# Joint attention: the mixed map is turned ahead of the value products and the second scores

## The chip, the cores and the metric

One core of a Trainium2 chip. The metric is the device time of one execution in microseconds, as the median of several runs. The profile is of one execution of its own, so every duration quoted from it is of that run.

## The reference

Two transformer blocks on 1024 tokens of width 1024 follow one another. The first has two attention mixers, a cross attention to a memory, and a routed layer of 32 experts; the second has four mixers, gates and a gated MLP. The change touches only the two attention mixers of the first block, which the kernel runs as one:

```python
# differential attention, 8 heads, for a block of 128 queries
sc1 = q1 @ k1.T * scale - slope * dist ;  sc2 = q2 @ k2.T * scale - slope * dist
a   = softmax(causal(sc1)) - lam * softmax(causal(sc2))      # the mixed map
o   = a @ v ;  o = o * rsqrt(mean(o*o) + eps) * gain
# latent attention, 8 heads, for the same block
p   = softmax(causal(q @ k.T * scale))                       # the latent map
o   = p @ v
```

Heads have 64 value columns each in both mixers. The half heads of the differential attention have 32 query and key columns, those of the latent one 96.

## The kernel before, in words

`twin_attention` (L1490) computes both attentions together, head by head, in 8 x 8 = 64 items n; n // 8 is the head, and n % 8 picks one block of 128 queries from `ORDER` (0, 7, 1, 6, 2, 5, 3, 4) for the differential map, and block 7 - ORDER for the latent one. Being causal, a map of block t has (t+1) x 128 keys. So item 0 of a head has a differential map of 128 columns and a latent one of 1024, item 1 of 1024 and 128, item 2 of 256 and 896, item 3 of 896 and 256, and so on; the sum is nine blocks of 128 x 128 in every item, of which 36 of a head are differential ones.

An item goes through these operations:

- `score(n, m)` (L1595, matmuls at L1608): TensorE makes first scores (m = 0), second scores (m = 1) and latent scores (m = 2) in four shared PSUM banks. A score waits until VectorE has read the score that lay in its bank before (L1603). The latent one is three passes over split operands.
- `shift(n, m)` (L1663, L1679): VectorE moves the scores to SBUF, adds the distance bias or the causal mask and takes the row's extreme into `least`.
- `exponentials(n, m)` (L1728, L1734): ScalarE exponentiates in place and sums the row.
- `weigh(n)` (L1683): VectorE takes a reciprocal (L1687), a factor (L1689), and adds the second map, so scaled, to the first (L1692): the mixed map. It is done in step n+1.
- `turn_probs(kind, n)` (L1612, L1620): TensorE transposes a map in blocks of 128 x 128 into one of two PSUM banks `turned`, up to four blocks a piece. The mixed map of item n is turned in step n+2, the latent one in step n+1. The turn waits for the map (L1614), and each piece for the copy of the piece two turns before it (L1618). Where that one was a head's output rows, it waits for VectorE's scaling of them.
- `copy_turned(kind, n)` (L1739, L1745): ScalarE copies a piece into one of nine SBUF slots; the slot must have been read by earlier value products (L1744). A mixed map of two pieces takes slots that the value products of the same step free.
- `multiply(r, half)` (L1623, L1634): TensorE multiplies the turned maps of items 2r and 2r+1 by the values, four terms in the first half and five in the second, each term for both attentions; in step n this is pair (n-4)//2.
- Once a head `copy_out` (L1748), `turn_rows` (L1638, steps 4 and 6) and `scale_rows` (L1696, L1705) turn the outputs back to rows and normalise them.

Every engine has its steps written out by hand, n from 0 to 70, in one fixed order; nothing is reordered at run time. The order in which pieces alternate between the two `turned` banks is listed in `order_of_turns` (L1539): mixed, rows, latent in each step. VectorE's order in a step is shift first, shift second, weigh(n-1), output rows, shift latent (L1714). ScalarE's is copy mixed(n-2), exponential of the first, copy of the outputs, copy latent(n-1), exponentials of the second and the latent map (L1758). SP loads the rows of the next head but one when the latent scores of an earlier head are done (L1579), and POOL splits the latent rows of the next head into two parts, two casts and two subtractions (L1588, L1590), once they have landed.

Of the kernel before, what the change touches and what calls it, by code (L numbers as in the profile page):

```python
# [1489 lines left out]
def twin_attention(k, heads, vd, vm, mix, spare):  # L1490
# [7 lines left out]
    N, MAPS, SLOTS_SB = DIFF_HEADS * ST, 3, 9  # L1498
    ORDER = (0, 7, 1, 6, 2, 5, 3, 4)
    PER_PAIR = 6  # L1500
    with k.phase() as ctx:
# [19 lines left out]
        def tile_of(kind, n):  # L1521
            return ORDER[n % ST] if kind == "diff" else ST - 1 - ORDER[n % ST]
# [13 lines left out]
        def cols_of(t):  # L1536
            return slice(ORDER.index(t) * P, ORDER.index(t) * P + P)
# [12 lines left out]
        def freed(item):  # L1550
            kind, p = bank_user_before[item]
            return (scaled, p + 1) if kind == "rows" else (copied, p + 1)
# [5 lines left out]
        def width(kind, n):  # L1558
            return (tile_of(kind, n) + 1) * P

        def scores_of(n, m):
            at = ((1, 0, 2), (0, 2, 0))[n % 2][m] * HALF
            return score_banks[:, at:at + width("diff" if m < 2 else "latent", n)]

        def score_before(n, m):
            return score_of(n, m) - (((3, 2, 4), (2, 2, 2))[n % 2][m])

        def pieces_of(kind, n):
            return range(first_piece[kind, n], last_piece[kind, n] + 1)

        def score_of(n, m):

            return 3 * n + m

        @block.sync
        def _(sp):
            load(sp, 1)
            for h in range(2, DIFF_HEADS):
                sp.wait_ge(products, score_of((h - 2) * ST + ST - 1, 2) + 1)  # L1579
                load(sp, h)  # L1580
# [12 lines left out]
        @block.tensor  # L1593
        def _(pe):
            def score(n, m):  # L1595
                h, b = n // ST, n // ST % 2
                kind, rows = ("diff", 3 * DIFF_HALF) if m < 2 else ("latent", MLA_QK)
                parts = ((dq[b][m], dk[b][m]),) if m < 2 else ((lq[b][0], lk[b][0]), (lq[b][0], lk[b][1]), (lq[b][1], lk[b][0]))
                t, s = tile_of(kind, n), score_of(n, m)
                pe.wait_ge(k.heads_in[b], 16 * TWIN_LOADS * (h // 2 + 1))  # L1600
                if m == 2:
                    pe.wait_ge(*((latent_lows, 2 * h) if h else (first_lows, 2)))
                if score_before(n, m) >= 0:  # L1603
                    pe.wait_ge(shifted, score_before(n, m) + 1)
                for i, (q, keys) in enumerate(parts):
                    for at in range(0, width(kind, n), HALF):
                        to = min(at + HALF, width(kind, n))
                        last = nc.tensor.matmul(scores_of(n, m)[:, at:to], q[0:rows, t * P:(t + 1) * P],  # L1608
                                                keys[0:rows, at:to], start=(i == 0), stop=(i == len(parts) - 1))
                last.then_inc(products, 1)  # L1610

            def turn_probs(kind, n):  # L1612
                source = first_map[n % MAPS] if kind == "diff" else latent_map[n % 2]
                pe.wait_ge(mixed if kind == "diff" else latent_exps, n + 1)  # L1614
                for p in pieces_of(kind, n):
                    _, _, start, end = pieces[p]
                    if ("piece", p) in bank_user_before:
                        pe.wait_ge(*freed(("piece", p)))  # L1618
                    for c in range(start, end):
                        last = nc.tensor.transpose(turned[bank_of["piece", p]][:, c - start, :], source[:, c * P:(c + 1) * P], k.ident[:])  # L1620
                    last.then_inc(turns, 1)

            def multiply(r, half):  # L1623
                h, n = r // 4, 2 * r
                a, b = ORDER[n % ST], ORDER[n % ST + 1]
                if half == 0 and r % 2 == 0 and h:
                    pe.wait_ge(out_copied, 2 * h - 1 + r % 4 // 2)
                pe.wait_ge(copied, last_piece["diff", n + 1] + 1)
                terms = [(b, c) for c in range(4)] if half == 0 else [(b, c) for c in range(4, b + 1)] + [(a, c) for c in range(a + 1)]
                for t, c in terms:  # L1630
                    for m, (kind, V) in enumerate((("diff", vd), ("latent", vm))):
                        own = n if (kind == "diff") == (t == a) else n + 1
                        p = first_piece[kind, own] + c // 4
                        last = nc.tensor.matmul(out_ps[m * HD:(m + 1) * HD, cols_of(t)], V[:, c, h * HD:(h + 1) * HD],  # L1634
                                                turned_sb[p % SLOTS_SB][:, c % 4, :], start=(c == 0), stop=(c == t))
                last.then_inc(values, 1)

            def turn_rows(h, a):  # L1638
                pe.wait_ge(out_copied, 2 * h + 2)
                pe.wait_ge(*freed(("rows", 2 * h + a)))  # L1640
                for t in range(4):
                    last = nc.tensor.transpose(turned[bank_of["rows", 2 * h + a]][:, t, :], out_sb[:, cols_of(4 * a + t)], k.ident[:])
                last.then_inc(row_turns, 1)

            for n in range(STEPS):
                if n < N:
                    score(n, 0)
                if 4 <= n <= N + 3:
                    multiply((n - 4) // 2, n % 2)
                if n < N:  # L1650
                    score(n, 1)
                if 2 <= n <= N + 1:
                    turn_probs("diff", n - 2)
                if n in row_step:
                    turn_rows(*row_step[n])
                if n < N:
                    score(n, 2)
                if 1 <= n <= N:
                    turn_probs("latent", n - 1)
# [67 lines left out]
        def _(act):  # L1727
# [11 lines left out]
            def copy_turned(kind, n):  # L1739
                for p in pieces_of(kind, n):  # L1740
                    _, _, start, end = pieces[p]
                    act.wait_ge(turns, p + 1)
                    if p >= SLOTS_SB:
                        act.wait_ge(values, slot_freed(p))  # L1744
                    nc.scalar.activation(turned_sb[p % SLOTS_SB][:, 0:end - start, :], turned[bank_of["piece", p]][:, 0:end - start, :],  # L1745
                                         ACT.Copy).then_inc(copied, 1)
# [3703 lines left out]
```

## Time and profile before

| | us |
|---|---|
| median of 3 runs | 3126.14 |
| lowest, highest | 3122.52, 3129.31 |
| profiled execution | 3133.14 |
| its span | 3131.3 |
| TensorE busy in the span | 2922.7 (93%) |
| VectorE busy | 1982.9 (63%) |
| ScalarE busy | 1575.5 (50%) |
| GpSimd busy | 560.6 (18%) |

PE is TensorE's matmul, PEld its weight load, DVE VectorE, ACT ScalarE, POOL GpSimd, SP the engine that issues most DMAs. Matmuls are pipelined, so that the listed durations of neighbours overlap: what a group takes of the engine's time is read from its start to the start of the next one. Records of the same kind in a row are merged in the timeline ("x8"). Some matmul records can be missing, so a count may fall short. "[0.56 <-DVE twin_least L1679]" behind a row says that the engine was idle for 0.56 us before it, and which result ended that. The core's tile names are those of the code, buffer numbers left out; a tile can carry the name of another that has the same place in memory (`mix_h_low` and `mix_h_high` hold the query and key rows, `fr_w` is four of the nine slots).

### The profile page before, as it was taken

Reading aid. Unit: us, or ns where it says so; the run is one execution under the profiler, and the core shown is the slowest. Engines: PE = TensorE matmul, PEld = TensorE weight load, DVE = VectorE, ACT = ScalarE, POOL = GpSimd, SP = SyncE. Lnnn points to the kernel's source line nnn. Section 1 sums busy time; section 2 is a strip of 40 time slices with the busy share of each in tenths; the row PEclk is TensorE's granted clock in tenths of the full one; section 3 lists DMA queues with packets and bytes.
Section 4 is the critical chain, followed back from the end, with each engine's and each line's share of the span. In section 5 each row is a group of like instructions: output and inputs, shape, how many; then the busy total and the mean of one; then the engine's idle time right before and its main releaser. Section 6 shows DMA issues by size and latency. Waiting matters only on the chain. (4 is left out here: it accounts for less than half of the span.)

```text
span 3131.3 us, 40927 instructions
## 1 busy us (share of the span) xinstructions
PE 2922.7 (93%) x14977; PEld 2394.9 (76%) x14977; DVE 1982.9 (63%) x2874; ACT 1575.5 (50%) x2518; POOL 560.6 (18%) x452
## 2 busy tenths in 40 slices
PE   8998998998969999969999999989899899999999
PEld 6765776776858878868777888777787678888887
DVE  5437887424678888873543445575576676666685
ACT  5326888533458888854521444444443433232443
POOL 0001110000233333320412101123200032222000
PEclk9998999999979999989999999999999999999999
DMA  3334231221178888772354545577664133333643
GB/s 115 95 123 121 62 92 44 79 80 44 75 262 289 300 285 297 259 228 97 104 167 141 131 135 154 154 242 223 217 212 141 66 109 107 101 101 115 245 152 115
DMA packets 304555, 475.72 MB, mean 152 GB/s; under 512 B 48675, under 2 KB 196202, under 8 KB 291814
## 3 DMA queue, kind: packets, MB, share of 16 engines
q1 hardware_dynamic: 279718, 427.70, 42.9%
q10 hardware_dynamic: 9088, 28.58, 2.4%
q0 software_dynamic: 15552, 16.82, 1.9%
q8 instruction: 122, 2.00, 0.3%
q14 instruction: 75, 0.61, 0.1%
HBM read 410.55 MB, written 125.87 MB: 171 GB/s over the span
## 5 line engine op out<-in xcount | busy, mean ns | idle before, releaser
L2924 DVE TENSOR_TENSOR moe_wgu_low<-moe_raw,moe_wgu_high 128x2048 fp32r<-128x2048 f32 x94 | 211.2, 2289 | 47.3 <-ACT moe_wgu_high L2861 45.2
L239 PE MATMUL ga_gate<-second_h_high,ga_ws_high 128*128 128x512 f32 x448 | 189.0, 422 | 16.5 <-DVE ga_ws_low L4325 12.2
L2861 ACT ACTIVATE moe_wgu_high<-moe_raw 128x2048 fp32r<-128x2048 f32 x92 | 171.2, 1909 | 20.2 <-ACT moe_y L2870 20.2
L241 PE MATMUL ga_gate<-second_h_high,ga_ws_low 128*128 128x512 f32 x448 | 178.8, 399 | 0.0
L240 PE MATMUL ga_gate<-second_h_low,ga_ws_high 128*128 128x512 f32 x448 | 178.3, 398 | 0.0
L3032 POOL DMA_INDIRECT moe_rows<-scratch_ffn_rows,slot_of_block x47 | 110.5, 2350 | 223.6 <-PE moe_turned L2814 155.5
L239 PE MATMUL up_bank<-second_h_high,up_w_high 128*128 128x512 f32 x352 | 138.8, 394 | 10.8 <-DVE up_w_low L3642 7.5
L239 PE MATMUL pr_acc<-second_h_high,pr_ws_high 128*128 128x512 f32 x336 | 137.6, 409 | 4.9 <-DVE pr_stage L3359 4.1
L240 PE MATMUL up_bank<-second_h_low,up_w_high 128*128 128x512 f32 x352 | 138.3, 393 | 0.0
L241 PE MATMUL up_bank<-second_h_high,up_w_low 128*128 128x512 f32 x352 | 138.2, 393 | 0.0
L240 PE MATMUL pr_acc<-second_h_low,pr_ws_high 128*128 128x512 f32 x336 | 131.8, 392 | 0.0
L241 PE MATMUL pr_acc<-second_h_high,pr_ws_low 128*128 128x512 f32 x336 | 131.8, 392 | 0.0
L3684 DVE TENSOR_TENSOR X<-X,up_bank 128x512 f32<-128x512 f32 x132 | 90.6, 687 | 63.2 <-PE up_bank L241 60.1
L4351 DVE TENSOR_TENSOR ga_stage<-ga_stage,ga_gate 128x512 f32<-128x512 f32 x96 | 65.9, 686 | 97.8 <-PE ga_gate L241 58.7
L239 PE MATMUL down_acc<-second_h_high 128*128 128x512 f32 x300 | 116.7, 389 | 0.0
L240 PE MATMUL down_acc<-second_h_low,second_h_high 128*128 128x512 f32 x300 | 116.7, 389 | 0.0
L241 PE MATMUL down_acc<-second_h_high,second_h_low 128*128 128x512 f32 x300 | 116.7, 389 | 0.0
L2880 ACT ACTIVATE moe_down_ws_high<-moe_raw_down 128x1024 fp32r<-128x1024 f32 x94 | 99.7, 1062 | 31.4 <-PE moe_down L241 31.4
L239 PEld LDWEIGHTS ga_gate<-second_h_high,ga_ws_high 128*128 128x128 f32 x448 | 86.6, 193 | 33.7 <-DVE ga_ws_low L4325 14.0
L2935 DVE TENSOR_TENSOR moe_down_ws_low<-moe_raw_down,moe_down_ws_high 128x1024 fp32r<-128x1024 f32 x94 | 110.7, 1219 | 1.8 <-ACT moe_down_ws_high L2880 1.7
L3765 POOL TENSOR_TENSOR up_sum<-up_raw 128x512 f32<-128x512 f32 x21 | 28.0, 1331 | 430.9 <-DVE up_sum L3642 256.4
L239 PE MATMUL up_bank<-up_t_high,up_w_high 128*128 128x512 f32 x264 | 102.8, 389 | 1.6 <-DVE up_w_low L3642 1.6
(691 smaller groups left out, 8697.1 us busy)
## 6 DMA issues: line engine op xcount, KB each, us to landing
moe_raw<-in_w_expert_gate_dram SPq DMA_DIRECT2D x32, 1024.0 KB, 4.9
moe_raw<-in_w_expert_up_dram SPq DMA_DIRECT2D x32, 1024.0 KB, 6.8
moe_raw_down<-in_w_expert_down_dram SPq DMA_DIRECT2D x32, 1024.0 KB, 7.4
scratch_gates<-ga_stage SPq DMA_DIRECT2D x96, 256.0 KB, 3.1
scratch_expert_rows<-moe_y ACTq DMA_DIRECT2D x46, 512.0 KB, 4.9
ga_w<-in_w_in_dram SPq DMA_DIRECT2D x92, 256.0 KB, 3.7
scratch_hidden<-X SPq DMA_DIRECT2D x77, 256.0 KB, 2.2
down_rows<-scratch_hidden SPq DMA_DIRECT2D x73, 256.0 KB, 3.1
```

The lines of the kernel that those rows point to most:

```text
L239: nc.tensor.matmul(out, w[0], x[0], start=start, stop=False)
L240: nc.tensor.matmul(out, w[0], x[1], start=False, stop=False)
L241: return nc.tensor.matmul(out, w[1], x[0], start=False, stop=stop)
L2861: nc.scalar.activation(wgu[i % 2][0][:, :, m, :], raw[(2 * i + m) % RAW][:].rearrange("p (c n) -> p c n", n=FF), ACT.Copy).then_inc(up_hig ...
L2880: nc.scalar.activation(w_down[0][:, c * D:(c + 1) * D], raw_down[i % RAW_DOWN][:, c * D:(c + 1) * D], ACT.Copy).then_inc(down_highs, 1)
L2924: nc.vector.tensor_tensor(wgu[i % 2][1][:, :, m, :], raw[(2 * i + m) % RAW][:].rearrange("p (c n) -> p c n", n=FF), wgu[i % 2][0][:, :, m, ...
L2935: nc.vector.tensor_tensor(w_down[1][:, c * D:(c + 1) * D], raw_down[i % RAW_DOWN][:, c * D:(c + 1) * D], w_down[0][:, c * D:(c + 1) * D], ...
L3032: k.nc.gpsimd.indirect_dma_start(out=rows[i % 2][:], out_offset=None, in_=k.scratch["ffn_rows"], in_offset=bass.IndirectOffsetOnAxis(ap=sl ...
L3684: nc.vector.tensor_tensor(out, x, bank_at(f, bank_i), ALU.add).then_inc(combos, 1)
L3765: nc.gpsimd.tensor_tensor(sums[0][:, :, :], block_of(f, 2), block_of(f, 3), ALU.add).then_inc(w_sums, 1)
L4351: nc.vector.tensor_tensor(stage[t][:], prior[:], bank[:], ALU.add).then_inc(added, 1)
```

## The change

In TensorE's list of a step, the turn of the mixed map of two steps ago moves from behind the second scores to directly behind the first scores. The other lists, the order of the banks and all waits stay as they are.

```diff
@@ -1645,12 +1645,12 @@
             for n in range(STEPS):
                 if n < N:
                     score(n, 0)
+                if 2 <= n <= N + 1:
+                    turn_probs("diff", n - 2)
                 if 4 <= n <= N + 3:
                     multiply((n - 4) // 2, n % 2)
                 if n < N:
                     score(n, 1)
-                if 2 <= n <= N + 1:
-                    turn_probs("diff", n - 2)
                 if n in row_step:
                     turn_rows(*row_step[n])
                 if n < N:
```

## Rows read from the trace of the kernel before

**Rows 1.** By stretch: length; busy PE, PEld, DVE, ACT, POOL (instructions); PEclk, DMA share, GB/s.

```profile
255.00:536.00 281.00, 257.24 (x2272) 208.94 (x2272) 231.87 (x610) 236.67 (x594) 50.72 (x28) 0.96 0.26 60
372.00:408.00 36.00, 33.63 (x309) 27.43 (x305) 31.54 (x81) 31.00 (x78) 10.01 (x6) 1.00 0.28 67
271.00:275.00 4.00, 1.23 (x4) 1.07 (x5) 3.75 (x6) 1.14 (x2) 3.92 (x3) 0.58 0.00 0
```

**Rows 2.** Who waited for whom in the stage 255 to 536 us; in total, times, longest.

```profile
ACT twin_latent L1734 <- DVE twin_least L1679: 24.8, 24, 3.2
DVE twin_second L1679 <- PE twin_scores L1608: 20.1, 34, 0.9
PE twin_scores L1608 <- DVE twin_least L1679: 12.8, 16, 3.4
...
DVE twin_factor L1687 <- ACT twin_second L1734: 8.2, 16, 1.0
```

**Rows 3.** Timeline of TensorE: start us, duration us, what, idle before and its releaser.

```profile
373.62 1.04 PE L1620 MATMUL twin_turned<-ident,twin_first 128*128 128x128 f32 x8
374.42 0.36 PE L1608 MATMUL twin_scores<-mix_h_low 96*128 96x256 f32 x1
...
396.86 0.32 PE L1634 MATMUL twin_out<-twin_pt,vd 128*64 128x128 f32 x1
...
398.10 0.73 PE L1608 MATMUL twin_scores<-mix_h_high 96*128 96x512 f32 x2
...
400.88 0.36 PE L1608 MATMUL twin_scores<-mix_h_high 96*128 96x256 f32 x1
401.17 0.32 PE L1634 MATMUL twin_out<-twin_pt,vd 128*64 128x128 f32 x1
...
402.19 0.39 PE L1608 MATMUL twin_scores<-mix_h_high 96*128 96x256 f32 x1
...
403.84 0.65 PE L1608 MATMUL twin_scores<-mix_h_high 96*128 96x512 f32 x2
...
406.29 0.65 PE L1608 MATMUL twin_scores<-mix_h_high 96*128 96x512 f32 x2 [0.56 <-DVE twin_least L1679]
```

**Rows 4.** Timeline of VectorE, a filling step and the middle of the stage.

```profile
269.75 2.87 DVE L1692 SCALAR_TENSOR_TENSOR twin_first<-twin_second,twin_factor,twin_first 128x1024 f32<-128x1024 f32 x1
...
371.90 1.08 DVE L1679 CUSTOM_DVE_ANT_0 twin_latent<-twin_scores,causal 128x896 f32<-128x896 f32 x1
...
398.88 1.23 DVE L1679 CUSTOM_DVE_ANT_0 twin_second<-twin_scores,dist 128x1024 f32<-128x1024 f32 x1 [0.43 <-PE twin_scores L1608]
...
400.02 0.16 DVE L1687 RECIPROCAL twin_factor<-twin_sums 128x1 f32<-128x1 f32 x1
...
403.34 0.16 DVE L1687 RECIPROCAL twin_factor<-twin_sums 128x1 f32<-128x1 f32 x1 [0.29 <-ACT twin_second L1734]
...
403.85 1.28 DVE L1692 SCALAR_TENSOR_TENSOR twin_first<-twin_second,twin_factor,twin_first 128x1024 f32<-128x1024 f32 x1
405.05 1.09 DVE L1679 CUSTOM_DVE_ANT_0 twin_latent<-twin_scores,causal 128x896 f32<-128x896 f32 x1
...
408.59 1.17 DVE L1692 SCALAR_TENSOR_TENSOR twin_first<-twin_second,twin_factor,twin_first 128x256 f32<-128x256 f32 x1
...
412.43 1.15 DVE L1692 SCALAR_TENSOR_TENSOR twin_first<-twin_second,twin_factor,twin_first 128x896 f32<-128x896 f32 x1
...
413.80 0.69 DVE L1705 TENSOR_TENSOR X<-twin_turned,twin_inverse 128x512 f32<-128x512 f32 x1
```

**Rows 5.** Timeline of ScalarE, a copy out of a turned bank.

```profile
409.89 0.60 ACT L1745 ACTIVATE fr_w<-twin_turned 128x512 f32<-128x512 f32 x1
```

**Rows 6.** Timeline of POOL, splitting the next head's latent rows.

```profile
269.18 2.35 POOL L1590 TENSOR_TENSOR mix_h_low<-mix_h_low 96x1024 fp32r<-96x1024 f32 x1
...
404.61 1.42 POOL L1588 CAST mix_h_low<-mix_h_low 96x1024 fp32r<-96x1024 f32 x1 [25.75 <-DMA mix_h_high<-scratch_qk]
...
409.55 2.44 POOL L1590 TENSOR_TENSOR mix_h_low<-mix_h_low 96x1024 fp32r<-96x1024 f32 x1
```

## The prediction, made before the changed kernel was run

> **What bounds the kernel now.** One function changes, the joint attention, so I read first where it stands and how full its engines are. It runs from 255 to 536 us of a span of 3131.3 us [rows 1]. In a middle stretch TensorE is busy 33.6 us of 36, ScalarE 31.0 and VectorE 31.5, at a granted clock of 1.00 [rows 1]. No engine has much to spare, and none is simply full: the three pass work round in a ring. The period shows it. The same shift (128x896, the latent one of step 2 of a head; steps are counted 0 to 7 within a head) starts at 371.90 and at 405.05 [rows 4]: 33.15 us per head of eight steps. Time is gained or lost only if this period changes.
>
> The waits [rows 2] say which hand-overs are late: ScalarE for the latent shift (24.8 us), VectorE for the second scores (20.1 us in 34 waits), TensorE for the latent shift that frees its banks (12.8 us in 16 waits, two per head, one of them 3.4 us while the stage fills). VectorE waits for the second scores' exponentials, 8.2 us. Nowhere does the list have TensorE waiting for the mixed map: the products and second scores that stand in front of the turn cover it.
>
> The timeline gives the order of one step. In step 2, TensorE starts the first scores at 400.88, the value products at 401.17, and the second scores at 402.19, with the turn of the mixed map behind them [rows 3]. VectorE often starts on the second scores the moment they end: in step 1 they end at 398.10+0.73 = 398.83, and the shift starts at 398.88 [rows 3, 4]. In step 3 the second scores have to wait 0.56 us, until 406.29, for the bank that the latent shift frees [rows 3]. The mixed map of step 1, which step 3 turns, is ready only at 403.85+1.28 = 405.13 [rows 4].
>
> **The change, part by part.** It adds and removes no instruction, no byte and no DMA. On TensorE it moves 64 turns (36 blocks per head) past the value products and the second scores. Neither the SP nor the POOL queue is touched. Loads and POOL work follow the latent scores of an earlier head, and move with them.
>
> (1) The turn carries its wait for the mixed map forward, and the value products and second scores now stand behind that wait. This closes a new ring: mixed map of step n-2, turn, value products, second scores of n, their shift, the mixing of n-1, and so on. Per head, by rows:
> - turns: eight blocks are issued in 374.42-373.62 = 0.80 us [rows 3], 0.10 each: 36 are 3.7 us.
> - value products: the half of four terms 402.19-401.17 = 1.02, that of five 398.10-396.86 = 1.24 [rows 3]; four of each, 9.0 us.
> - second scores, to their end: 0.73 us for 1024 keys, 0.39 for 256, 0.65 for 896 [rows 3]; the eight widths of a head sum to 4.1.
> - shift of the second scores, until the reciprocal: 400.02-398.88 = 1.14 for 1024 keys [rows 4]; eight widths, 5.4.
> - reciprocal and factor: 403.85-403.34 = 0.51 [rows 4], eight times 4.1.
> - mixing: 1.28 for 1024 keys, 1.15 for 896, 1.17 for 256 [rows 4]; eight widths, 7.2.
> - hand-overs: 0.04 us from scores' end (398.83) to shift, and some 0.10 from VectorE to TensorE (latent shift over at 406.14, scores at 406.29) [rows 3, 4]; eight times both, 1.1.
>
> The sum is 34.6 us per head, already more than 33.15. It was no ring before, because the mixed map was needed only after the second scores.
>
> (2) Three places stretch it. The step before 1 has the widest latent scores (1024 keys, three passes), so TensorE reaches the turn of step 1 some 0.6 us after the map is ready. In steps 5 and 7 the bank of the turn was used last by the head's output rows, two turns earlier, and is free only when VectorE has scaled them. In step 4 the mixing ends at 412.43+1.15 = 413.58 and that scaling at 413.80+0.69 = 414.49 [rows 4]: the turn of step 5 loses the 0.9 us between. That of step 7 loses 0.6, since no reciprocals stand in between there. Ring and stretches make 34.6+2.1 = 36.7 us, 3.55 more than now. Followed step by step, the second scores come later by 0.05 to 1.1 us in each step, and nothing gives it back.
>
> (3) What hides what. In even steps the turn also needs ScalarE's copy of the previous latent map out of the bank. It is turned just before; only the first scores, some 0.3 us, now lie between. A copy of 512 columns takes 0.60 us and may have ScalarE's exponential in front [rows 5]. I cost this at nothing, for the mixed map comes later still by my steps (at step 4 by 0.2 us, at step 0 by 0.1). Without that cover, each 0.1 us by which a copy is late costs 0.1. On ScalarE the copy of a mixed map with two pieces still waits for the value products of its own step to free the slots. So the turn's coming first gains it nothing.
>
> (4) POOL. It splits the next head's latent rows in a fixed place of the head: from the first cast at 404.61 to the last subtraction, which starts at 409.55 and takes 2.44 [rows 6]. In the filling steps, mixing that takes 1.28 us took 2.87, beside a POOL subtraction from 269.18 to 271.53 [rows 4, 6]: it started only when that was over. The shifts next to it (1.09 at 405.05) are untouched. In the new order the mixing of step 1 comes 0.8 us later against POOL, just as the first cast begins, and that of step 2 by 1.7 us, into the second subtraction. The price for each of six heads lies between -0.15 us (POOL is the one held up, and mixing of 256 keys no longer takes 1.17) and +1.75 (both wait). Which comes first at step 1 hangs on 0.2 us of a DMA's landing, so I take half of the span, 5 us in all.
>
> The Trainium skill ("SBUF — State Buffer", Who interferes with whom) says the port pair of the two engines is an exclusive lock for the whole instruction, also for a VectorE operation with two SBUF inputs against a GpSimd operation that reads SBUF. The 2.87 us of the trace agree. By it the upper of my two ends would hold whenever POOL is first.
>
> (5) Ends of the stage. The first value products come in step 4, the last scores in step 63: 7.5 heads run in the ring. While it fills, the turn of step 3 gets out of the way of that step's latent scores, which gives some 1 us; in the drain the last products wait for copies that come 0.4 us later.
>
> Sum: 7.5 x 3.55 = 26.6, less 0.6, plus 5: **31 us slower**. The profiled execution took 3133.1 us, 7 above the median of the three runs (3126.1, from 3122.5 to 3129.3), so it would come out near 3164, and the median at 3157. A change under 0.2% (6 us) can't be told from none.
>
> **The rivals.**
> - *The turn fills the hole (faster).* In steps 3 and 5 TensorE stands before the second scores, 0.63 us each ([rows 2], without the longest: 9.4 us in 15 waits). If the mixed map were there in time, the turn would be done in that hole: 1.27 us per head, 10 us in all, 3116. It decides at the point where the mixed map precedes the end of the first scores; in step 3 it comes at 405.13 against 404.49 [rows 3, 4]. That speaks against it. 6%.
> - *Slack swallows it (no change).* VectorE is idle 4.5 us of 36 [rows 1], and its waits for an exponential, 8.2 us in 16 [rows 2], could absorb a late shift. But the ring of part 1 doesn't go through those waits. Within 6 us, 5%.
> - *Half of it.* If the stretches of part 2 are covered and POOL costs nothing, the period is 34.6: 1.45 x 7.5 = 11, 3137. 12%.
> - *Both POOL collisions in every head, or the copies late as well*: 27+11 = 38 and up to 47: 3164 to 3173. 14%.
> - *TensorE's clock falls.* In the stage it is 1.00, and in the filling stretch from 271 to 275 us, with 1.23 us of PE work in 4, 0.58 [rows 1]. The new waits are 0.4 to 0.9 us long, and today's 0.56 [rows 3] leave the clock alone. If it fell to the lower of its levels, TensorE's 16.8 us of the ring would up to double, 126 us in all: 3280; if in every other head, 3217. 3%.
>
> The Trainium skill ("TensorE: Matmul & The Clock Gate", Part 4) says that transposes don't count for the clock as other matmuls do; that is what could bring this rival about, with wait and turn now back to back. In this trace eight transposes in a row after the 0.56 us hole went at full clock, which does not bear it out.
>
> **How the numbers follow.** The forecast (27 to 37 us, by POOL's part) has 60%. The five rivals take 40. With 89% in cases over 6 us the change is slower; 5% the same, 6% faster. The range runs from half of it to late copies, 3136 to 3173; it leaves out the faster case, the unchanged one and the clock.
>
> **What would show it.** In the profile of the changed kernel: the period between two 128x896 latent shifts 36.5 to 38.5 us instead of 33.15; a new wait of TensorE's turn or its weight load for VectorE's mixing (L1692), some 0.1 to 1 us long, in most steps; waits of VectorE for the second scores up from 20 to over 35 us; waits of TensorE for the latent shift nearly gone; the turn of steps 5 and 7 released by VectorE L1705; mixing of 256 or 1024 keys longer where it meets POOL. It is wrong if the period stays within 0.8 us of 33.15, or if TensorE's new waits are put down to ScalarE's copies.

## The result and the profile after

The changed kernel takes **3169.05 us** (median of four runs, 3164.26 to 3179.48) against 3127.72 us for the kernel before. One of the four runs behind that 3127.72 took 6322.98 us; without it the median is the 3126.14 of the table. The ratio of the runs is 1.0133, 95% interval 1.0113 to 1.0153: some 42 us slower. The profiled execution took 3170.65 us, its span 3168.9. That is 37.6 us more span than before.

The loss is in the joint attention. Its last work, the scaling of the last output rows, in the changed kernel and in the one before:

```profile
577.45 1.29 DVE L1705 TENSOR_TENSOR X<-twin_turned,twin_inverse 128x512 f32<-128x512 f32 x2
```

```profile
535.09 1.29 DVE L1705 TENSOR_TENSOR X<-twin_turned,twin_inverse 128x512 f32<-128x512 f32 x2
```

The stage ends 42.4 us later, and what follows it took 4.8 us less in this profile than in the one of before. The last 128x896 latent shift of the stage starts at 542.83 us against 504.52, while the first one, while the stage fills, starts at 272.63 against 272.54. So 38.2 us lie in seven heads, 5.46 us each, and the other 4.1 in the half head behind. The waits of the stage, after (in total, times, longest), to be held against [rows 2]:

```profile
DVE twin_second L1679 <- PE twin_scores L1608: 71.4, 62, 2.3
PEld twin_turned L1620 <- DVE twin_first L1692: 55.1, 48, 2.7
PE twin_turned L1620 <- DVE twin_first L1692: 27.3, 34, 2.3
...
PE twin_turned L1620 <- DVE X L1705: 10.9, 12, 1.2
...
PE twin_turned L1620 <- ACT twin_pt L1745: 4.9, 3, 1.6
PE twin_turned L1620 <- ACT fr_w L1745: 4.8, 4, 1.6
...
DVE twin_factor L1687 <- ACT twin_second L1734: 0.7, 2, 0.6
...
PE twin_scores L1608 <- DVE twin_least L1679: 0.6, 1, 0.6
```

TensorE's turn now waits for VectorE's mixing (L1692), where nothing of the kind stood before: 55.1 us in 48 waits of its weight load. The 27.3 us in 34 waits of its matmul are mostly the same waits, seen from the other row of one turn (at 387.08 below one turn has both), so the two aren't added: 48 of the 64 turns wait. VectorE waits for the second scores 71.4 us, not 20.1. The wait of the second scores for their bank has gone from 12.8 us to 0.6, and that of the reciprocal for an exponential from 8.2 to 0.7. ScalarE's copies as releasers of the turn come to 9.7 us in seven waits. Nothing was saved that the new wait doesn't cost several times over.

One place in the timeline of the changed kernel, steps 3 and 4 of a head, all engines, and the latent shift of the next head (start us, duration us, what):

```profile
385.66 1.36 DVE L1692 SCALAR_TENSOR_TENSOR twin_first<-twin_second,twin_factor,twin_first 128x1024 f32<-128x1024 f32 x1
...
386.02 3.24 POOL L1590 TENSOR_TENSOR mix_h_low<-mix_h_low 96x1024 fp32r<-96x1024 f32 x1
...
386.95 1.08 DVE L1679 CUSTOM_DVE_ANT_0 twin_latent<-twin_scores,causal 128x896 f32<-128x896 f32 x1
...
387.08 0.86 PEld L1620 LDWEIGHTS twin_turned<-ident,twin_first 128*128 128x128 f32 x8 [0.93 <-DVE twin_first L1692]
387.08 1.10 PE L1620 MATMUL twin_turned<-ident,twin_first 128*128 128x128 f32 x8 [0.56 <-DVE twin_first L1692]
...
388.11 0.32 PE L1634 MATMUL twin_out<-twin_pt,vd 128*64 128x128 f32 x1
...
389.35 0.67 PE L1608 MATMUL twin_scores<-mix_h_high 96*128 96x512 f32 x2
...
390.06 1.09 DVE L1679 CUSTOM_DVE_ANT_0 twin_second<-twin_scores,dist 128x896 f32<-128x896 f32 x1 [1.01 <-PE twin_scores L1608]
...
390.32 2.38 POOL L1590 TENSOR_TENSOR mix_h_low<-mix_h_low 96x1024 fp32r<-96x1024 f32 x1
...
391.58 1.40 DVE L1692 SCALAR_TENSOR_TENSOR twin_first<-twin_second,twin_factor,twin_first 128x256 f32<-128x256 f32 x1
...
393.04 0.44 PE L1620 MATMUL twin_turned<-ident,twin_first 128*128 128x128 f32 x2 [1.64 <-ACT twin_pt L1745]
...
425.57 1.08 DVE L1679 CUSTOM_DVE_ANT_0 twin_latent<-twin_scores,causal 128x896 f32<-128x896 f32 x1
```

Mixing ends at 385.66+1.36 = 387.02, and the turn starts at 387.08 after 0.56 us of idleness; products at 388.11, second scores at 389.35, their shift at 390.06 after VectorE has stood still for 1.01 us. That is the ring of part 1, link by link. The period in this head is 425.57-386.95 = 38.62 us; the first is 36.2, the other six are 39.0 on average, above the 36.5 to 38.5 that I had named as the sign. The mixing of 256 keys, 1.17 us in [rows 4], takes 1.40 here, beside POOL's subtraction that began at 390.32. The turn of step 4 waits 1.64 us; the profile puts it down to ScalarE's copy, but the mixing ends at 392.98, just ahead of the turn.

TensorE's clock after that wait, in the changed kernel (stretch: length; busy PE, PEld, DVE, ACT, POOL; PEclk, DMA share, GB/s):

```profile
391.50:393.00 1.50, 0.00 (x0) 0.00 (x0) 1.46 (x3) 1.50 (x6) 1.20 (x1) 1.00 0.00 0
394.00:396.00 2.00, 2.00 (x17) 1.72 (x14) 0.97 (x5) 1.36 (x6) 0.00 (x0) 0.67 0.00 0
396.00:398.00 2.00, 2.00 (x9) 1.81 (x8) 1.97 (x5) 0.00 (x0) 0.00 (x0) 0.50 0.00 0
398.00:400.00 2.00, 2.00 (x24) 1.79 (x25) 1.75 (x5) 1.84 (x5) 0.00 (x0) 0.97 0.00 0
```

After the wait the granted clock falls from 1.00 to 0.50, the lower of its two levels, for some 3.5 us. Four of the seven heads show that; before, the clock was 1.00 in the middle of the stage.

### The profile page after: what moved, and what is told of

Read it like the earlier page. It is cut to its first block and busy times, and to the rows that moved or that the text cites. A ratio compares the mean times of both kernels' runs of the same rounds, so it can differ in the third digit from the quotient of the medians.

```text
span 3168.9 us, 40927 instructions
## 1 busy us (share of the span) xinstructions
PE 2930.3 (92%) x14977; PEld 2400.8 (76%) x14977; DVE 1982.9 (63%) x2874; ACT 1577.4 (50%) x2518; POOL 562.6 (18%) x452
## 3 DMA queue, kind: packets, MB, share of 16 engines
q1 hardware_dynamic: 279718, 427.70, 42.4%
```

## The experiments

All times are device medians, with the ratio to the kernel before on the same chip. The period is that of the 128x896 latent shifts; a mean period leaves out the first head.

**1. The turn between products and second scores.**

```diff
                 if n < N:
                     score(n, 0)
-                if 2 <= n <= N + 1:
-                    turn_probs("diff", n - 2)
                 if 4 <= n <= N + 3:
                     multiply((n - 4) // 2, n % 2)
+                if 2 <= n <= N + 1:
+                    turn_probs("diff", n - 2)
                 if n < N:
                     score(n, 1)
```

> Turn of the mixed map between the value products and the second scores. Ring theory (mixed map, turn, products, second scores, their shift, mixing): without the 9.0 us of products the ring is 34.6-9.0 = 25.6 us per head and binds nothing; left is only the lateness of the second scores by the turn itself, 0.1 to 0.5 us a step, less where VectorE or a bank was late anyway: period 34 to 35 us, 8 to 14 us slower than before (3135 to 3142). Rival (it is the place ahead of the second scores that costs, the products don't matter): most of the 42 us stays, period over 37. Rival (late copies out of the turned banks in even steps): the products are cover again, period near 33.2.

Measured: 3121.81 us, ratio 0.998 [0.997, 0.999]: 6.6 us less than before, small but clear of the noise. The period is 32.18 us. The timeline of step 3 and the next head's latent shift:

```profile
399.21 1.08 DVE L1679 CUSTOM_DVE_ANT_0 twin_latent<-twin_scores,causal 128x896 f32<-128x896 f32 x1
...
399.82 1.09 PE L1620 MATMUL twin_turned<-ident,twin_first 128*128 128x128 f32 x8
400.67 0.65 PE L1608 MATMUL twin_scores<-mix_h_high 96*128 96x512 f32 x2
...
431.39 1.08 DVE L1679 CUSTOM_DVE_ANT_0 twin_latent<-twin_scores,causal 128x896 f32<-128x896 f32 x1
```

The turn starts at 399.82, right behind the products, and the mixed map has been there for 0.5 us. It is over when the bank of the second scores is free: they start at 400.67 without the 0.56 us wait of [rows 3]. The waits of the mixing for an exponential fall from 8.2 to 2.8 us. So the ring theory was right that the products are what makes the difference, and my size for the rest was wrong in sign. In step 3 what stands behind the turn is not late, since it waited there anyway.

**2. POOL's work cut to 16 columns, in the changed kernel.**

```diff
-    nc.gpsimd.tensor_copy(high[0:MLA_QK, :], raw[0:MLA_QK, :].bitcast(F32))...
+    nc.gpsimd.tensor_copy(high[0:MLA_QK, 0:16], raw[0:MLA_QK, 0:16].bitcast(F32))...
...
-    nc.gpsimd.tensor_tensor(raw[0:MLA_QK, :], raw[0:MLA_QK, :].bitcast(F32), high[0:MLA_QK, :], ...
+    nc.gpsimd.tensor_tensor(raw[0:MLA_QK, 0:16], raw[0:MLA_QK, 0:16].bitcast(F32), high[0:MLA_QK, 0:16], ...
```

> The changed kernel with POOL's casts and subtractions of the next head's latent rows cut to 16 of 1024 columns (the latent attention of heads 1 to 7 is left wrong by it, the other engines' work is the same). Ring theory with the port as its second term: mixing of 1024 and 256 keys back to 1.28 and 0.48 us, the wait of 1.6 us in step 4 and the clock's fall behind it gone, period of all heads like the one without POOL work, about 37 us: 10 to 14 us faster than the changed kernel, 28 to 32 slower than before (3155). Rival (the port costs nothing, the extra beyond my sum is in waits for copies): within 3 us of the changed kernel (3169), and the clock still falls.

Measured: 3160.04 us (3156.52 to 3162.89), ratio 1.0101 [1.0084, 1.0119], 9 us faster than the changed kernel, just short of the 10 to 14 expected. The clock is 1.00 in the middle of the stage, where the changed kernel's falls are. The latent shift of two heads, and mixing, turn and products beside the second:

```profile
381.45 1.08 DVE L1679 CUSTOM_DVE_ANT_0 twin_latent<-twin_scores,causal 128x896 f32<-128x896 f32 x1
...
418.12 1.28 DVE L1692 SCALAR_TENSOR_TENSOR twin_first<-twin_second,twin_factor,twin_first 128x1024 f32<-128x1024 f32 x1
419.32 1.08 DVE L1679 CUSTOM_DVE_ANT_0 twin_latent<-twin_scores,causal 128x896 f32<-128x896 f32 x1
...
419.46 1.09 PE L1620 MATMUL twin_turned<-ident,twin_first 128*128 128x128 f32 x8 [0.48 <-DVE twin_first L1692]
420.49 0.32 PE L1634 MATMUL twin_out<-twin_pt,vd 128*64 128x128 f32 x1
...
378.00:456.00 78.00, 65.82 (x590) 53.53 (x590) 56.23 (x158) 60.98 (x155) 2.65 (x9) 1.00 0.27 62
```

The period is 419.32-381.45 = 37.87 us, and between 37.86 and 38.15 in all heads but the first. This is the ring without collisions, and 1.17 us more than my 36.7. Followed through a head, the links (mixing, hand-over, turn, products, second scores, shift, reciprocal and factor) add up to the whole period, so the ring is what sets it. Two of them are longer than in my sum.

The first is the turn: eight blocks take 420.49-419.46 = 1.03 us to the first product, not 0.80. Over the eight turns of a head the same reading gives 5.0 us against my 3.7. It is not the wait ahead of the turn that does this. In experiment 3 the same turn has no idle time in front and takes 386.02-385.06 = 0.96:

```profile
385.06 1.04 PE L1620 MATMUL twin_turned<-ident,twin_first 128*128 128x128 f32 x8
386.02 0.32 PE L1634 MATMUL twin_out<-twin_pt,vd 128*64 128x128 f32 x1
```

What differs from the 0.80 of [rows 3] is what stands behind: scores there, value products here. So 0.16 us of the difference come with what follows the turn, and 0.07 at most with the wait.

The second is a copy in step 4:

```profile
386.08 0.48 DVE L1692 SCALAR_TENSOR_TENSOR twin_first<-twin_second,twin_factor,twin_first 128x256 f32<-128x256 f32 x1
...
386.51 0.98 ACT L1745 ACTIVATE twin_pt<-twin_turned 128x512 f32<-128x512 f32 x2
...
387.26 0.41 PE L1620 MATMUL twin_turned<-ident,twin_first 128*128 128x128 f32 x2 [1.36 <-ACT twin_pt L1745]
```

The map is ready at 386.56 and the turn starts at 387.26, released by ScalarE's copy out of the bank: 0.7 us that I had put at nothing. In the changed kernel POOL's work holds the mixing of that step up until 392.98, and the turn follows at 393.04, so the copy no longer shows.

**3 and 4. VectorE mixes before it shifts the second scores**, in the changed kernel and in the one before:

```diff
+                if 1 <= n <= N:
+                    weigh(n - 1)
                 if n < N:
                     shift(n, 1)
-                if 1 <= n <= N:
-                    weigh(n - 1)
```

> The changed kernel, with VectorE mixing item n-1 before it shifts the second scores of item n. Ring theory: the mixing no longer stands behind products and second scores of its own step, so the ring is cut, and TensorE's waits for L1692 shrink from 82 us to under 30; what remains is the direct lateness and waits for exponentials: period 33 to 36. Rival (the turn merely delays everything behind it, or copies do): within 5 us of the changed kernel.

> The kernel before, with VectorE mixing item n-1 before it shifts the second scores of item n: the control for the last one. Its mixing waited for exponentials in steps 2 and 4 already, so these waits grow by up to a shift's length: period 33 to 35, 0 to 15 us slower than before.

Measured: 3157.47 us (3149.81 to 3160.53), ratio 1.0085 [1.0064, 1.0107], with the turn in front; 3153.09 us (3149.57 to 3154.36), 1.0081 [1.0064, 1.0098], with the turn where it was. Two waits of the first of them, over the stage:

```profile
DVE twin_factor L1687 <- ACT twin_second L1734: 44.7, 32, 2.0
...
PEld twin_turned L1620 <- DVE twin_first L1692: 0.3, 1, 0.3
```

The wait of TensorE's weight load for L1692 falls from 55.1 us to 0.3: the ring is cut, as the theory said. In its stead the mixing waits for exponentials, 44.7 us. Both kernels are 25 to 30 us slower than before, against the 0 to 15 that I had expected of the second, and both mean periods, 36.8 and 36.9 us, lie above what I expected (33 to 36, 33 to 35). Cutting the ring here is no remedy.

The two means are alike by chance. In the second kernel TensorE's clock falls in five of the seven heads, in the first in one. A head of the second kernel without a fall, and the latent shifts at its ends:

```profile
382.00:417.00 35.00, 31.98 (x284) 25.61 (x284) 27.42 (x74) 29.50 (x74) 6.54 (x5) 1.00 0.29 69
...
381.92 1.08 DVE L1679 CUSTOM_DVE_ANT_0 twin_latent<-twin_scores,causal 128x896 f32<-128x896 f32 x1
417.45 1.09 DVE L1679 CUSTOM_DVE_ANT_0 twin_latent<-twin_scores,causal 128x896 f32<-128x896 f32 x1
```

At full clock its period is 417.45-381.92 = 35.53 us, with a fall 37.1 (granted clock 0.95); the first kernel takes 36.4 at full clock. So with the ring cut the place of the turn costs 0.8 us a head, not 5.9.

**5 and 6. The turn moved in even steps only, and in odd steps only.**

```diff
+                if 2 <= n <= N + 1 and n % 2 == 0:     # experiment 6: == 1
+                    turn_probs("diff", n - 2)
                 if 4 <= n <= N + 3:
                     multiply((n - 4) // 2, n % 2)
                 if n < N:
                     score(n, 1)
-                if 2 <= n <= N + 1:
+                if 2 <= n <= N + 1 and n % 2 != 0:     # experiment 6: != 1
                     turn_probs("diff", n - 2)
```

> The turn moved ahead of products and second scores in even steps only (mixed maps of 128 to 512 keys). Ring theory: the ring is closed only when both kinds of step stand behind their mixed map; with the odd steps as before, only direct lateness is left: the even steps' copy out of the bank (0.5 to 1.2 us) and the turn (0.3 to 0.6 us), about 2 to 3 us per head of the 5.5 that the full change costs. Period 35 to 36, 15 to 22 us slower than before. Rival (the copies out of the banks, which only even steps wait for, carry the loss): all of it stays, period over 37.

> The turn moved in odd steps only (mixed maps of 640 to 1024 keys). Ring theory: direct lateness alone, 1 to 2 us per head, most of it in step 3, where the mixed map comes 0.65 us after the first scores: period 34 to 35.2, 7 to 16 us slower than before. Together with the even-only kernel less than the full change's 42 us. Rival (copies): nothing, period 33.2. Rival (the hole of steps 3 and 5 is filled, as between products and second scores): under 33.

Measured: even steps only 3166.66 us (3163.3 to 3177.4), ratio 1.0129 [1.0105, 1.0153], mean period 38.4; odd steps only 3146.70 us (3144.11 to 3148.21), 1.0062 [1.0046, 1.0079], mean period 36.5. Both lose more than I said, and together more than the full change. The mixing of 256 keys in either kernel shows part of the reason:

```profile
354.25 2.49 DVE L1694 SCALAR_TENSOR_TENSOR twin_first<-twin_second,twin_factor,twin_first 128x256 f32<-128x256 f32 x1
```

```profile
491.23 2.50 DVE L1694 SCALAR_TENSOR_TENSOR twin_first<-twin_second,twin_factor,twin_first 128x256 f32<-128x256 f32 x1
```

(Two added lines shift L1692 to L1694.) With either order this mixing starts beside POOL's second subtraction and takes 2.5 us in place of 1.17, in six heads with the odd steps moved and in four with the even ones. The clock is another part: it falls in four heads of the odd-only kernel (period 36.6 to 36.8, against 36.2 without a fall) and in four of the even-only one. In the last head, which has no POOL work, the odd-only kernel needs 545.80-510.98 = 34.82 us from the mixing of 512 keys of the head before to its own, against 33.15 before the change. So its direct cost is 1.7 us per head, as expected. The other 1.4 at full clock are about what the collision adds to the mixing.

In the even-only kernel the turn's weight load waits 23.5 us in 20 waits for the mixing, and its matmul 21.8 us in 33 waits for copies out of the banks. The next two runs ask about these copies and about POOL.

**7. The even-only kernel, with the latent copy ahead of the first exponential in odd steps.**

```diff
+                if 1 <= n <= N and n % 2:
+                    copy_turned("latent", n - 1)
                 if n < N:
                     exponentials(n, 0)
...
-                if 1 <= n <= N:
+                if 1 <= n <= N and n % 2 == 0:
                     copy_turned("latent", n - 1)
```

> The even-only kernel (3166.7), with ScalarE copying the latent map out of the bank ahead of the first exponential in odd steps. Its TensorE waited 22 us for ScalarE's copies, in 33 times, and 31 us for the mixing. Theory of a second ring (latent turn of an odd step, its copy behind an exponential, the mixed turn of the even step behind that copy, products, second scores, shift, mixing, latent shift, and the odd step's second scores again): the copy leaves earlier by up to half an exponential, 0.3 to 0.6 us in each of four steps, period 36.5 to 37.8 instead of 38.4, 5 to 14 us faster than the even-only kernel. Rival (the copies are late, but only the mixed map binds): within 3 us of 3166.7, the waits going over to the mixing.

Measured: 3163.60 us (3160.59 to 3171.18), ratio 1.0121 [1.0100, 1.0143]. The medians are 3 us apart, which tells nothing; in the profiles the mean period is 37.4 us against 38.4, and the matmul's waits for copies are 13.2 us in place of 21.8. But the heads differ by up to 3 us among themselves, by POOL's collisions, and the clock, which falls in four heads of the even-only kernel, stays at 1.00 here. So this is a hint and no more.

**8. The even-only kernel, with POOL's work cut as in experiment 2.**

> The even-only kernel (3166.7, 38.4 us per head) with POOL's casts and subtractions cut to 16 columns, as in the full change (the latent attention of heads 1 to 7 is left wrong). Reading of its trace: in the last head, which has no POOL work, it is only about 2.5 us behind the kernel before; the rest of its loss is mixing of 256 or 1024 keys that takes 2.5 to 3.3 us beside POOL. So the period falls to 35.4 to 36.0 in every head, and the time to 3143 to 3150. Against this: if the ring through ScalarE's copies alone made the loss, period and time stay within 0.5 and 4 us of the even-only kernel.

Measured: 3155.65 us (3154.33 to 3158.65), ratio 1.0088 [1.0071, 1.0105]; period 36.9. Releasers of its turn over the stage, and step 4 of a head:

```profile
PE twin_turned L1620 <- ACT fr_w L1747: 18.0, 22, 1.3
PEld twin_turned L1620 <- DVE twin_first L1694: 15.1, 16, 1.0
...
PE twin_turned L1620 <- ACT twin_pt L1747: 10.8, 16, 1.3
...
385.18 0.48 DVE L1694 SCALAR_TENSOR_TENSOR twin_first<-twin_second,twin_factor,twin_first 128x256 f32<-128x256 f32 x1
...
387.22 0.41 PE L1620 MATMUL twin_turned<-ident,twin_first 128*128 128x128 f32 x2 [1.35 <-ACT twin_pt L1747]
```

Neither side of the expectation was met: the collisions, and the falls of the clock that went with them, made 11 us, not 20, and without them the even steps still cost 36.9-33.15 = 3.75 us per head. I had read 2.5 us from the end of the last head, where the last mixing comes early because no further scores stand in front of it; up to the mixing of 512 keys that head had shown 36.90 us too. (The kernel before needs 33.15 in its last head too, which has no POOL work, so that is the number to compare with.) The matmul of the turn waits 28.8 us for copies. Its weight load waits 15.1 us for the mixing, but in no even step is the mixed map the last to come: in step 4 it is ready at 385.66, 1.56 us before the turn, and in steps 0, 2 and 6 0.7 to 1.0 us before. So in even steps moved alone the turn waits for ScalarE's copy of the latent map out of the bank, and not for the mixed map; the chain behind that copy was not followed further. The full change, also without collisions, costs 4.72 a head. That is less than the even and the odd steps add up to (3.75 and 1.7). My statement that only both kinds of step together close a ring is refuted: the even ones alone make the period 36.9 us, through ScalarE's copies.

**9 and 10. One value product per block and kind**, before and changed:

```diff
-                terms = [(b, c) for c in range(4)] if half == 0 else [(b, c) for c in range(4, b + 1)] + [(a, c) for c in range(a + 1)]
+                terms = [(b, 0)] if half == 0 else [(a, 0)]
...
-                                                turned_sb[p % SLOTS_SB][:, c % 4, :], start=(c == 0), stop=(c == t))
+                                                turned_sb[p % SLOTS_SB][:, c % 4, :], start=True, stop=True)
```

> The kernel before with one value product per query block and kind in place of up to eight (all other products are left out, so both attentions' outputs are wrong; waits and order are the same). TensorE loses some 6.5 us per head and VectorE becomes the bound at its 29 to 30 us per head: period 29.5 to 31.5. Control for the next one.

> The changed kernel with the same products left out. Ring theory: the products are a term of the ring, so its 37.9 us (without POOL's collisions) fall by about 7 to 31 plus some collisions: period 31 to 33, and the gap to the control shrinks from 5.5 us per head to 1 or 2. Rival (copies or banks, not the ring): the gap stays at 4 or more.

Measured: before, 3126.71 us, ratio 0.9999 [0.9988, 1.0009], mean period 33.1; changed, 3122.68 us, 0.9978 [0.9966, 0.9989], mean period 33.1. Two latent shifts of the changed kernel, cut short:

```profile
370.22 1.08 DVE L1679 CUSTOM_DVE_ANT_0 twin_latent<-twin_scores,causal 128x896 f32<-128x896 f32 x1
...
403.17 1.08 DVE L1679 CUSTOM_DVE_ANT_0 twin_latent<-twin_scores,causal 128x896 f32<-128x896 f32 x1
```

The changed kernel gains 39.0-33.1 = 5.9 us a head by it, and 46 us in all: the products are in its ring. The order of before gains nothing in time. Its expectation failed: I had put VectorE's 29 to 30 us as the new bound, but its mean period stayed at 33.1.

Two things hold it there, and the trace parts them. In four of its seven heads the clock falls, once or twice (to 0.90 on average from 368 to 402 us). A head without a fall, and the latent shifts at its ends:

```profile
303.00:335.00 32.00, 26.08 (x172) 19.48 (x172) 28.76 (x77) 29.10 (x74) 6.99 (x5) 1.00 0.31 75
...
302.88 1.09 DVE L1679 CUSTOM_DVE_ANT_0 twin_latent<-twin_scores,causal 128x896 f32<-128x896 f32 x1
334.84 1.09 DVE L1679 CUSTOM_DVE_ANT_0 twin_latent<-twin_scores,causal 128x896 f32<-128x896 f32 x1
```

At full clock the period is 334.84-302.88 = 31.96 us, 1.2 less than with the products; the falls take it back. What keeps it above VectorE's 29 to 30 was not settled; the second scores wait for banks 36.9 us in 34 waits. At full clock the changed kernel takes 32.95. So the gap between the two orders, 5.9 us a head with the products, is 1.0 without them, as expected, and the equal means hide that.

**11 and 12. The turn between products and second scores in odd steps only, and in even steps only.**

```diff
+                if 2 <= n <= N + 1 and n % 2:          # experiment 12: n % 2 == 0
+                    turn_probs("diff", n - 2)
                 if n < N:
                     score(n, 1)
-                if 2 <= n <= N + 1:
+                if 2 <= n <= N + 1 and n % 2 == 0:     # experiment 12: n % 2
                     turn_probs("diff", n - 2)
```

> Odd steps: the turn between products and second scores; even steps as before. The turn between them made the kernel faster (period 32.18 against 33.15). Theory: the gain comes from the odd steps alone, where the turn is done in the hole in which the second scores wait for their bank, so that latent scores, latent turn and ScalarE's copies come earlier; in even steps VectorE waits for the second scores already, and a turn in front of them is a loss of 0.1 to 0.4 us a step. So this one is the fastest: period 31.3 to 32.1, 3112 to 3121. Rival (the even steps' earlier copies make the gain): period 33 or more, 3125 to 3132.

> Even steps: the turn between products and second scores; odd steps as before. By the theory a loss of 0.1 to 0.4 us in each of four steps of a head, partly taken up by VectorE's waits for exponentials: period 33.2 to 34.3, 3128 to 3137. By the rival this is the faster half: period 32.2 or less, 3120.

Measured: odd 3123.11 us, ratio 0.9988 [0.9978, 0.9998], period 32.47, above the 31.3 to 32.1 expected; even 3129.83 us, 1.0006 [0.9995, 1.0018], period 33.43 in four heads and near 34 in two. The gain is in the odd steps (0.68 us a head), and the even steps alone lose 0.28, as the theory says, though their time can't be told from the one before. But the two together gain 0.97, more than the odd steps alone, so experiment 1 remains the fastest version. Why the even steps help once the odd ones are moved was not looked into.

## Why the prediction was right, and where it was off

Forecast were 31 us and a range of 3136 to 3173; measured were 42 us and 3169, near its upper end. That is outside the 27 to 37 us that had 60%, and in the band of a rival with 14% (both POOL collisions, or late copies), though mostly because of the turns, which that rival doesn't name. Direction and mechanism hold, the size of some terms does not.

- **The ring (part 1)** is shown, not only argued. The turn waits for the mixing in 48 steps of 64. The period falls by 5.9 us a head when the products are left out (experiment 10), that of the order of before, at full clock, by 1.2 (9). With the mixing moved out of the ring, the 55.1 us of waits are 0.3 and the turn's place costs 0.8 us a head (3, 4). With the products ahead of the wait the loss becomes a gain (1).
- **Its sum** was 34.6, with part 2 36.7 us; measured without collisions were 37.87 (2). The term that was mis-sized is the turns: 3.7 us from a row of eight blocks with scores behind them, where 5.0 was right with value products behind them. In 7.5 heads this is 10 us of the 11 that I missed. The two totals aren't quite alike: the sum has mixing of 256 keys at 1.17 us, which is a collision, and the run without POOL's work took 0.48. Like for like it was 36.0 against 37.87; 1.3 of the difference are the turns, and most of the rest is the copy of step 4. (The hand-over from VectorE to TensorE, 0.10 in the sum, is 0.15 by the rows cited there; in the changed kernel it is 0.06. And eight blocks in 0.80 us make 36 of them 3.6, not 3.7.)
- **The stretches (part 2)**: step 5 and step 7 were to be released by L1705. They are: 10.9 us in 12 waits. Their size holds as well: in experiment 2 steps 1, 5 and 7 wait 0.5, 1.0 and 0.7 us beyond the hand-over, against 0.6, 0.9 and 0.6.
- **The copies, costed at nothing (part 3)**: in the full change 9.7 of the 48 us for which the turn's matmul stands idle are put down to them, and five of those seven waits end with the mixing as well. But that is POOL's doing. Without its collisions the copy of step 4 costs 0.7 us a head (2), where I had the map later by 0.2. Without the odd steps the copies are what the even steps wait for (8).
- **POOL (part 4)**: 5 us were taken. The last latent shift starts 7.4 us later, counted from the first, than with POOL's work cut: 270.20 against 262.83 us. An estimate of the clock's part: from the mixing of 256 keys to that of 384 the four heads with the fall take 11.90, 10.92, 11.66 and 10.92 us, a head with the same collision and no fall 10.67; together 2.7 us. That leaves 4.7 for POOL. That it is so near my 5 is in part luck: my sum had 0.7 us a head of collision in it already, and in step 4 the copy would have held the turn for 0.7 us anyway. The mixing of 256 keys that starts at 391.58 ends at 392.98, 0.28 us after POOL's subtraction of 390.32+2.38 = 392.70. The same 0.28 stands in all six heads, and mixing of 1024 keys ends 1.08 us after the POOL operation that it meets: 0.20 less than what they take alone (0.48 and 1.28). So the mixing waits for the whole operation, but for a fifth of a microsecond. This is the full wait that the Trainium skill ("SBUF — State Buffer", Who interferes with whom) describes. In no head do both waits together add more than 1.1 us to the 1.28 and 1.17 of the sum, against the 1.75 of the upper bound.
- **The clock**, a rival with 3%, came true in small. It falls in four heads, for some 3.5 us each, not in the whole stage.
- **The ends (part 5)**: 7.5 heads less 0.6 us were taken. The first head grew by 3.1 us, the six behind it by 5.9 each, and the half head at the end by 4.1.
- **The rival of the filled hole** was rightly small for this change, which turns ahead of the products. It is real one place later, behind them (1).

## What to carry to other kernels

Before an operation that waits is moved forward, list all that then stands behind its wait, and follow the loop back to the operation itself; if the loop's sum is longer than the present period, no idle time elsewhere pays for it. The gap of an engine is filled by what is ready when the gap begins, here behind the products, not in front of them. When a group of instructions is costed from its start to the start of the next one, take a row with the same kind of work behind it: the same eight blocks took 0.80 us before scores and 0.96 to 1.03 before products. And before two mean periods are called equal, compare heads at the same granted clock.

## What the runs showed of the hardware

- VectorE's mixing of two maps in SBUF waits for a POOL operation in progress. 256 keys take 0.48 us in the last head, which has no POOL work, and up to 2.5 us beside it. POOL waits as well: its subtraction takes 3.24 us where it meets a mixing of 1024 keys (386.02), and 2.38 where it began ahead of the mixing (390.32). The shifts, which read one operand from PSUM, take 1.08 us for 896 keys in every run shown, with POOL at work or not.
- TensorE's granted clock fell from 1.00 to 0.50 in a stage that was otherwise busy, in four heads of the changed kernel, 0.2 to 1.7 us after a wait of 1.63, 1.64, 1.36 or 1.62 us at the turn of step 4 had ended. The length of this wait alone does not decide it. In two other heads of that kernel waits of 1.63 and 1.62 us at the same place left the clock at 1.00, as did those of some 1.36 in experiment 2, and in experiment 7, whose clock is 1.00 from 300 to 530 us, one of 2.61 us:

```profile
498.66 0.65 PE L1608 MATMUL twin_scores<-mix_h_high 96*128 96x512 f32 x2 [2.61 <-DVE twin_least L1681]
```

- Eight turned blocks take 0.80 us of TensorE with scores behind them, 0.96 with value products behind them, and 1.03 with a wait in front as well; a single one takes 0.26 us between a wait and products.
